# Alternating rotated and plain projection jobs in a hybrid attention layer

### What does this kernel compute?

```python
h = rmsnorm(x, mix_norm)
aq, ak, av, bq, bk, bv, cq = split(h @ w_in)        # 512 columns each
aq = rope(rmsnorm(aq, a_q_norm)); ak = rope(rmsnorm(ak, a_k_norm))   # causal attention (A)
bq = rmsnorm(bq, b_q_norm); bk = rmsnorm(bk, b_k_norm)               # banded attention (B)
cq = rmsnorm(cq, c_q_norm)                                           # attention to the memory (C)
# o_a = diff_attention(aq, ak, av); o_b = band(bq, bk, bv); o_c = memory(cq)
# y = sum_i sigmoid(h @ w_gate)_i * (o_i @ w_branch_i); x = x + y @ w_out
```

### Which lines change?

The rotated jobs of the keys alternate with the plain ones of the banded keys, and the same for the queries; the weight units are requested in the order `ak`, `bk`, `aq`, `bq`. The positions of the value jobs and of `cq` stay. The order of jobs is a table, so all engines follow it; buffers are chosen by the count among the normalised or rotated jobs.

```diff
 JOBS = [(nm, 2 * g + i) for g in range(2) for nm in ("bv", "av") for i in range(2)]
-JOBS += [(nm, i) for nm in ("ak", "aq", "bk", "bq", "cq") for i in range(4)]
+JOBS += [(nm, i) for pair in (("ak", "bk"), ("aq", "bq"), ("cq",)) for i in range(4) for nm in pair]
...
-    per_tile += ["in_bv", "in_av", "in_ak", "in_aq", "in_bk", "in_bq", "in_cq"]
+    per_tile += ["in_bv", "in_av", "in_ak", "in_bk", "in_aq", "in_bq", "in_cq"]
```

### What does the profiler show before the change?

The page is one execution under the profiler, slowest core; times in us unless marked ns, Lnnn a source line. Parts: engine busy times, 40 slices in busy tenths (PEclk is TensorE's granted clock), DMA queues, the critical chain, the costliest instruction groups (busy, mean ns, idle before and its releaser), DMA issues.

```text
span 4201.6 us, 68857 instructions; the slowest of 8 cores (4179.0 to 4201.6 us)
## 1 busy us (share of the span) xinstructions
PE 3784.5 (90%) x22871; PEld 1957.2 (47%) x23164; DVE 1695.2 (40%) x2854; ACT 2357.3 (56%) x4160; POOL 171.2 (4%) x250
## 2 busy tenths in 40 slices
PE   7778979899888998889999899998999989999898
PEld 3434434454344544445455454454544545455453
DVE  3254333453345532454333543425434244333353
ACT  4255434654367543874339744496544975439853
POOL 0010001000010000100000000000000000000000
PEclk9979999899999999999999999999999999999999
DMA  9837987179851886326761266302463014640033
GB/s 175 155 61 138 167 195 160 38 156 184 195 130 39 191 198 176 79 67 184 210 179 39 82 178 218 134 17 73 152 198 134 23 46 158 198 146 32 17 134 117
DMA packets 105971, 543.24 MB, mean 129 GB/s; under 512 B 10272, under 2 KB 11552, under 8 KB 69536
## 3 DMA queue, kind: packets, MB, share of 16 engines
q1 hardware_dynamic: 79424, 375.00, 26.3%
q0 software_dynamic: 26208, 163.82, 23.3%
HBM read 632.33 MB, written 70.25 MB: 167 GB/s over the span
## 4 chain that ended last, share of the span: by engine, by line
PE 66%; ACT 10%; DVE 8%; issue 7%; DMA 6%; SPq 2%; ACTq 0%; DVEq 0%; another core or an unknown queue 0%; POOL 0%; POOLq 0%
PE psall L723 21%; PE psall L743 13%; PE psall L832 5%; PE psall L849 4%; PE psall L998 4%; PE psall L1013 3%; DMA wring<-scr 3%; PE psall L874 3%; PE psall L779 2%; PE psall L704 2%; PE psall L1024 2%; ACT ftmp L1059 2%; DMA wring<-wall 2%; ACT ftmp L1061 1%; PE psall L782 1%
## 5 line engine op out<-in xcount | busy, mean ns | idle before, releaser
L723 PE MATMUL psall<-hT,wring 128*128 128x512 bf16 x5136 | 1145.7, 382 | 75.7 <-DMA wring<-scr 63.5
L723 PEld LDWEIGHTS psall<-hT,wring 128*128 128x128 bf16 x5248 | 515.9, 98 | 702.0 <-issue 95.1
L743 PE MATMUL psall<-U,wring 128*128 128x512 bf16 (+1 forms) x3297 | 629.7, 345 | 16.0 <-DMA wring<-wall 13.6
L1411 DVE TENSOR_TENSOR ftmp<-ftmp,psall 128x512 f32<-128x512 f32 x352 | 242.1, 688 | 714.3 <-ACT ftmp L1152 714.3
L1147 ACT ACTIVATE ftmp<-psall 128x512 f32<-128x512 f32 x352 | 209.9, 596 | 527.2 <-PE psall L723 487.2
L743 PEld LDWEIGHTS psall<-U,wring 128*128 128x128 bf16 x3344 | 327.6, 98 | 291.4 <-issue 14.1
L1223 ACT ACTIVATE U<-psall 128x512 bf16<-128x512 f32 (+3 forms) x644 | 321.1, 674 | 29.8 <-PE psall L852 19.3
L849 PE MATMUL psall<-U,akT 64*128 64x512 bf16 (+3 forms) x1152 | 264.4, 382 | 54.0 <-DVE U L1453 21.5
L1099 ACT ACTIVATE U<-x_sb 128x512 bf16<-128x512 f32 x104 | 65.5, 629 | 430.2 <-DVE x_sb L1425 417.8
L782 PE MATMUL psall<-hT,wring 128*128 128x512 bf16 x1263 | 298.9, 379 | 2.7 <-DVE bkT L1453 2.1
L1425 DVE SCALAR_TENSOR_TENSOR x_sb<-psall,x_sb 128x512 f32<-128x512 f32 (+1 forms) x152 | 92.2, 607 | 474.1 <-PE psall L743 474.1
(11 more groups left out here) (141 smaller groups left out, 4496.7 us busy)
## 6 DMA issues: line engine op xcount, KB each, us to landing
wring<-scr SPq DMA_DIRECT2D x159, 1024.0 KB, 5.9
wring<-wall POOLq DMA_DIRECT2D x91, 1024.0 KB, 12.7
wring<-scr SPq DMA_DIRECT2D x78, 704.0 KB, 4.1
wring<-scr SPq DMA_DIRECT2D x57, 768.0 KB, 4.1
wring<-wall POOLq DMA_DIRECT2D x50, 704.0 KB, 8.3
scr<-wring SPq DMA_DIRECT2D x31, 1024.0 KB, 12.1
wring<-wall POOLq DMA_DIRECT2D x39, 768.0 KB, 7.9
x_sb<-xT SPq DMA_DIRECT2D x16, 1024.0 KB, 13.0
```

Of the source, the lines that this page charges most:

```text
L723: mm = e.matmul(ps[b][:, :], Wv(i, ((2 * (fc % 2) + part) * 8 + kc) * 128, 128), hT[:, kc, :], start=(kc == 0), stop=(kc == 7))
L743: mm = e.matmul(ps[b][:, cols], Wv(i, fc * 128, 128), hid(fc)[:, cols], start=(fc == 0), stop=(fc == NFC - 1))
L1411: e.tensor_tensor(out=sg, in0=sg, in1=bank_of(kg)[:, :], op=ALU.mult).then_inc(*release(kg))
```

### How long did it take before?

| | |
|---|---|
| median of three | 4209.79 us |
| profiled execution: its own time, its span | 4203.11 us, 4201.6 us |
| TensorE (PE) busy | 3784.5 us, 90% |
| ScalarE (ACT) busy | 2357.3 us, 56% |
| VectorE (DVE) busy | 1695.2 us, 40% |
| GpSimd (POOL) busy | 171.2 us, 4% |
| chain that ended last | PE 66%, ACT 10%, DVE 8%, issue 7%, DMA 6% |
| feature-major projection matmuls (L782), busy | 298.9 us |
| rotation matmul (L798) waits for VectorE's gain (L1453) | 22.4 us in 55 waits |
| load of a 1 MB unit, issue to landing | 5.9 us as bf16, 12.7 us converted |

### What was expected?

The prediction took the chain from statistic to rotation as the bound: 0.63 us more for each of 8 pairs, 5.0 us per tile, less some 1.5 us, so 3.5 us for 8 tiles, 28 us: 4238 us, range 4214 to 4254.

### Did it help?

Run time went up by 0.78%.

The median of 14 executions is 4238.66 us, against 4217.61 us for 14 of the kernel before. In runs taken side by side the ratio to the kernel before is 1.0078, 95% interval 1.0056 to 1.0099: the change makes the kernel slower by about 33 us (0.0078 x 4210; by the interval, 24 to 42 us).

A forecast was written before the change was run, and what follows sets the result against it.

The forecast's parts named there:

- the shared wait was paid once per pair: At TensorE's rotation matmul: the wait two rotated jobs shared is paid in every pair, 0.63 us more for each of 8 pairs.
- The chain takes 3.15 us, and a pair of a rotated and a plain job 5.09 us.: On TensorE: 3.15 us from statistic to rotation, then 0.216 us and eight plain matmuls, 1.73 us, make a 5.09 us pair.
- The stage grows by 3.5 us per tile, 28 us in all.: Key and query stage: 5.0 us more per tile, less some 1.5 us, gives 3.5 us for each of 8 tiles.
- The gross cost: Key and query pairs: 0.63 us more for each of 8 pairs, 5.0 us per tile, before the stage's ends give back.
- what the two ends of the stage give back: At the stage's first chain and its change to plain jobs, which wait already before: some 1.5 us back per tile.
- Earlier need of the banded keys' weights costs at most 3 us.: Banded keys' weights are needed three jobs earlier, against 12.7 us for a converting load: at most 3 us in an early tile.
- Before the change VectorE is full and sets the same pace as the chain.: Rotated jobs before, 2.52 us each: VectorE's work of 2.58 us and the chain's 2.55 us both give that pace.
- The way to a faster kernel: If VectorE's 2.58 us alone set the pace: pairs of 4.10 us save 0.36 us, 64 times, 4187 us; faster by over 0.5%: 0.07.

### Why was the prediction right: the shared wait was paid once per pair?

**The main cause** is a dependency chain that the alternating order no longer overlaps with a second one. Each rotated job of keys or queries has a small rotation matmul that TensorE, working in order, reaches two jobs later. It needs the normalised projection, and that comes out of a chain: a statistic (the matmul that averages the squares) on TensorE, logarithm and exponential on ScalarE behind the square of the next job, the gain on VectorE. From statistic to rotation this takes 3.15 us. With the rotated jobs in sequence two chains always overlap, so that a wait for one is a wait for the next as well: two jobs take 3.15 us plus the 1.94 us of matmuls behind the wait, (3.15 + 1.94) / 2 = 2.55 us each, and TensorE idled 0.4 us at a rotation (22.4 us in 55). Alternated with plain jobs, every chain stands alone. TensorE has ten matmuls to do meanwhile, 2.16 us, and the 1.0 us that is missing is paid at each of the 64 rotations; the profile shows 0.83 us of it as idle time, since the record of the matmul before runs on. A rotated and a plain job took 2.52 + 1.94 = 4.46 us before and 5.10 us after. TensorE's waits at the rotation rose from 22.4 to 53.8 us on one core, the stage from 380.9 to 412.1 us, and the kernel by 0.78%, about 33 us.

Two experiments show that it is this chain and not the order as such. With ScalarE's logarithm put ahead of the next square, which takes no work away, chain and pair both fell by 0.21 us (pair 5.10 to 4.89 us), and the stage from 412.1 to 398.1 us; the ratio to the kernel before went from 1.0078 to 1.0049, with intervals that overlap. With the rotation matmul one job later and PSUM's banks split so that neither rotation nor projection waits for the chain, the same alternating order had pairs of 4.10 us, the bare time of their 19 matmuls, and ran at 0.9933 of the kernel before.

Point by point:

- *The chain takes 3.15 us, and a pair of a rotated and a plain job 5.09 us.* Measured 3.15 and 5.10 us.
- *The stage grows by 3.5 us per tile, 28 us in all.* Measured 3.9 us per tile and 31.1 us in all. The gross cost, put at 0.63 us per pair or 5.0 us per tile, is 0.64 and 5.1 us; what the two ends of the stage give back was put at 1.5 us and is 1.2 us. That the forecast of 4238 us meets the median of 4238.66 us is luck: the growth forecast was 28 us and the growth measured about 33 us.
- *Earlier need of the banded keys' weights costs at most 3 us.* One wait of 1.5 to 1.9 us was seen on each of three cores, none on the other five. With the order in which weights are requested changed alone, the stage grew by 2.0 us in eight tiles.
- *Before the change VectorE is full and sets the same pace as the chain.* The reading of the rows was right, 2.58 us of work in jobs of 2.52 us, but as a limit this step failed, without harm to the sum. VectorE was full because its last sum, two inputs from SBUF, took 1.15 us while GpSimd's product ran beside it. With the rotation matmul one job later in the old order that sum took 0.69 us and VectorE idled before gains, yet jobs still took about 2.6 us and the kernel 1.0001 (0.9968 to 1.0034) of before. There the rotation waited for a bank that the next rotated job's chain frees, so the same chain set the same pace with VectorE no longer full. Whether VectorE's 2.58 us would hold the old order once the chain is out of the way is open, and it is the case that would speak for alternating.
- *The way to a faster kernel: if VectorE alone set the pace before and the chain shortened between plain jobs, pairs of 4.10 us and 4187 us.* With the change this did not happen. The pairs of 4.10 us exist, in the alternating kernel with late rotation and split banks, at a ratio of 0.9933 (about 4182 us), but not for the reason named: the chain keeps its length, and it is placement and banks that take it off TensorE's path.

In the alternating order, moving the rotation alone one job later gave only 1.0028, with pairs of 4.88 us: a projection then waited 0.62 us for a bank that a plain job's chain, just as long, frees. The 4.10 us that had been expected of that edit came from looking at one consumer of the chain's result and not at the buffers it holds. Splitting the banks alone left the pair at 5.10 us and gave 1.0095, since the stage's end got 1.3 us longer.

The Trainium skill, "PSUM — Partial Sum Buffer", section "Engine vs sequencer instructions", says that matmuls start and complete in program order. The traces agree: with the banks split and the rotation where the change has it, the projection behind the rotation had its weights and its bank, and TensorE still idled 0.83 us at the rotation matmul.

### What carries over to other kernels?

When an engine that works in order waits for a chain through other engines, ask how much of its own work lies between the start of the chain and its consumer, and how many chains share one wait; spreading the heavy items apart may relieve a busy engine and still multiply the waits. The cure is to move the consumer later and to check, in the same sum, every buffer that is held until the chain ends: here the late rotation alone gave a third of it and the split of the banks alone nothing, both together 1.4% against the change (1.0078 to 0.9933). An engine that looks full may be so only because it is slowed by a neighbour in the same window, so test its limit before building on it.

### What did the runs show of the hardware that was not expected?

VectorE's sum of two float32 tiles in SBUF (128x512, bf16 out) takes 0.69 us, and 1.15 us when GpSimd's product of a bf16 and a float32 tile runs beside it; GpSimd's product takes 1.15 to 1.17 us in both cases. VectorE's product that reads one operand from PSUM took 0.68 us in both. In the kernel before all 32 sums of the keys were slow; after the change all 64 sums of core 6 took 0.69 us, in the last tile with GpSimd's product over before the sum begins. These are the sum of the last two query jobs of before and GpSimd's product beside the first, timeline of core 6:

```profile
3790.27 1.17 POOL L1658 TENSOR_TENSOR ftmp<-qn,cos_sb 128x512 f32<-128x512 bf16 x1 [1.65 <-DVE qn L1453]
3790.54 1.45 DVE L1467 TENSOR_TENSOR U<-ftmp 128x512 bf16<-128x512 f32 x1
...
3793.35 0.69 DVE L1467 TENSOR_TENSOR U<-ftmp 128x512 bf16<-128x512 f32 x1
```

The slow sum, 1.45 us here because it starts earlier in the product, ends 0.55 us after GpSimd's product does (3791.99 and 3791.44), as if it had waited for nearly all of it. A sum of 1.15 us in the same tile, begun at 3782.91, also ends 0.55 us after its neighbour, a product that ran from 3782.35 to 3783.51. The Trainium skill, "SBUF — State Buffer", section "Who interferes with whom", says that a VectorE instruction with two inputs in SBUF contends with a GpSimd instruction that reads SBUF, and that one with at most one such input does not. Both halves agree with these durations. In the alternating order it cost nothing: with late rotation and split banks the sum took 1.16 us again, and the pair 4.10 us, the bare time of its matmuls.
